# Hybrid attention layer on eight cores: shorter search and tie steps, tie steps ahead of the first masks, four of the eight B score products moved among B's tiles

**Trace summary.** The page is one execution under the profiler, slowest core; times in us unless marked ns, Lnnn a source line. Parts: engine busy times, 40 slices in busy tenths (PEclk is TensorE's granted clock), DMA queues, the critical chain, the costliest instruction groups (busy, mean ns, idle before and its releaser), DMA issues.

```text
span 220.0 us, 3359 instructions; the slowest of 8 cores (218.1 to 220.0 us)
## 1 busy us (share of the span) xinstructions
PE 195.1 (89%) x1122; PEld 166.2 (76%) x1122; DVE 165.7 (75%) x373; ACT 134.4 (61%) x279; POOL 115.8 (53%) x136
## 2 busy tenths in 40 slices
PE   0399999999999999989999999869999959889980
PEld 0299999998888879668788888659999537688750
DVE  4289998773789999999999999956455875844452
ACT  2589979366683868364345166816776778935232
POOL 2224431649456999999999377500424203992010
PEclk9999999999999999999999999979999999999997
DMA  5999997604710573785716600000152200660002
GB/s 86 224 344 250 242 285 220 209 32 131 203 49 1 123 210 102 185 268 150 208 34 191 184 1 1 0 3 0 49 170 70 95 0 0 162 127 3 0 1 95
DMA packets 13681, 25.91 MB, mean 118 GB/s; under 512 B 2272, under 2 KB 3424, under 8 KB 13664
## 3 DMA queue, kind: packets, MB, share of 16 engines
q1 hardware_dynamic: 13664, 25.70, 42.2%
HBM read 25.17 MB, written 0.52 MB: 117 GB/s over the span
## 4 chain that ended last, share of the span: by engine, by line
DVE 42%; PE 40%; issue 5%; ACT 5%; DMA 4%; SPq 1%; POOL 1%; POOLq 0%; DVEq 0%
DVE hits L1343 18%; PE psum L850 8%; PE psum L852 7%; PE psum L851 7%; PE psum L845 5%; PE psum L1044 5%; DVE cand L1371 4%; DMA xraw<-xt 4%; DVE acc L1370 3%; DVE mag L1367 3%; DVE sm L1407 2%; PE psum L1010 2%; ACT sm L714 1%; DVE zb L1489 1%; ACT whi L555 1%
## 5 line engine op out<-in xcount | busy, mean ns | idle before, releaser
L432 POOL TENSOR_TENSOR wlo<-wraw,whi 128x512 fp32r<-128x512 f32 x56 | 71.9, 1315 | 45.3 <-ACT whi L555 43.4
L850 PE MATMUL psum<-whi,uhi 128*128 128x512 f32 (+1 forms) x128 | 50.8, 397 | 1.6 <-POOL wlo L432 1.6
L851 PE MATMUL psum<-wlo,uhi 128*128 128x512 f32 (+1 forms) x128 | 49.0, 383 | 0.0
L852 PE MATMUL psum<-whi,ulo 128*128 128x512 f32 (+1 forms) x128 | 48.9, 382 | 0.0
L555 ACT ACTIVATE whi<-wraw 128x512 fp32r<-128x512 f32 (+1 forms) x62 | 36.4, 624 | 10.0 <-DMA wraw<-wrest 10.0
L1343 DVE TENSOR_SCALAR_CACHE_REDUCE hits<-score,cand 128x1024 uint8<-128x1024 f32 x31 | 39.4, 1270 | 0.0
L850 PEld LDWEIGHTS psum<-whi,uhi 128*128 128x128 f32 x128 | 24.2, 189 | 8.2 <-POOL wlo L432 4.6
L852 PEld LDWEIGHTS psum<-whi,ulo 128*128 128x128 f32 x128 | 24.2, 189 | 4.0
L851 PEld LDWEIGHTS psum<-wlo,uhi 128*128 128x128 f32 x128 | 24.3, 190 | 3.3
L474 POOL TENSOR_TENSOR flo<-fraw,fhi 128x516 fp32r<-128x516 f32 x8 | 10.5, 1313 | 21.5 <-ACT fhi L592 21.5
L1185 DVE TENSOR_TENSOR plo<-psum,phi 128x512 fp32r<-128x512 f32 x16 | 10.8, 690 | 9.7 <-PE psum L852 5.7
(11 more groups left out here) (232 smaller groups left out, 446.3 us busy)
## 6 DMA issues: line engine op xcount, KB each, us to landing
wraw<-wrest SPq DMA_DIRECT2D x56, 256.0 KB, 3.4
xraw<-xt SPq DMA_DIRECT2D x7, 512.0 KB, 8.5
fraw<-wfirst SPq DMA_DIRECT2D x8, 258.0 KB, 6.1
wraw<-wkeys SPq DMA_DIRECT2D x6, 224.0 KB, 9.1
xraw<-xt SPq DMA_DIRECT2D x2, 256.0 KB, 5.7
caus<-caus SPq DMA_DIRECT2D x1, 512.0 KB, 5.0
h<-xrows SPq DMA_DIRECT2D x1, 512.0 KB, 5.6
fgain<-fgain SPq DMA_DIRECT2D x1, 512.0 KB, 7.1
```

The costliest lines, as they stand in the source:

```text
L432: g.tensor_tensor(split_of(c, 1)[:, k, 0:CHUNK_W[c]], raw, hi, ALU.subtract).then_inc(s_wlo, 1)
L850: te.matmul(dst, xh, wh, start=first, stop=False, **kw)
L851: te.matmul(dst, xh, wl, start=False, stop=False, **kw)
L852: return te.matmul(dst, xl, wh, start=False, stop=last, **kw)
```

**Starting point.**

| | before |
|---|---|
| time, median of 2 runs (lowest to highest) | 222.47 us (221.68 to 223.25) |
| profiled execution: its own time, span of its slowest core | 222.11 us, 220.0 us |
| spans of the 8 cores | 218.1 to 220.0 us |
| PE busy, share of the span | 195.1 us, 89% |
| DVE busy | 165.7 us, 75% |
| ACT busy | 134.4 us, 61% |
| POOL busy | 115.8 us, 53% |
| chain that ended last | DVE 42%, PE 40%, issue 5%, ACT 5%, DMA 4% |
| counts of the search, line 1343 | 31 plus the first, 1270 ns each |

**Computes.**

```python
# branch A: 8 heads, dilated windows; branch B: 8 heads over the keys that an indexer selects
index_score = einsum('bqhs,bqh->bqs', relu(sc_idx), iwb)          # (q, 1024)
index_score = where(key_pos <= t, index_score, -inf)
_, sel = lax.top_k(index_score, 256)                              # ties: lower place first
s = einsum('bqhd,bqkd->bqhk', qb, k_sel) * D ** -0.5
p = softmax(where(valid, s, -inf))
o_lat = einsum('bqhk,bqkc->bqhc', p, v_sel)
o_b = einsum('bshc,hcd->bshd', o_lat, w_uv)
y_a = rmsnorm(o_a * silu(za));  y_b = rmsnorm(o_b * silu(zb))
h = h + concatenate([y_a, y_b]) @ w_out
return rmsnorm(h)
```

**Modification.**

- Search: a step loses one small operation (`mag`), from four to three. The bits that a step flips are laid out once ahead of the loop (`flip`).
- Ties: five steps for seven. The last three full-width operations become one; all five now stand ahead of masks 0 and 1.
- Order: heads 8 to 11 have their scores earlier, among A's later heads (A's values later by a place), heads 12 to 15 among the first four tiles of B's first group. The second normalisation of A moves behind the low part of the first of these tiles.
- Place: `pt` lies where the first key pair's parts were, no longer where `phi` is, so B's first high part no longer waits for A's last values.
- Gate: the division of `zb` by the denominators is done by four operations, one per head, with the factor as a scalar for each row, and stands behind tiles 4 and 6 of the first group.

```diff
--- before.py
+++ after.py
@@ -52,6 +52,7 @@
 KT = D // P
 SCALE = HD ** -0.5
 BIG = 1e30
+OUT = 2.0 ** 100
 
 
 INTERVAL = 2 * P
@@ -87,7 +88,7 @@
 LAG_B = 2
 
 
-SCORES_J = {0: 14, 1: 15}
+SCORES_J = {0: 12, 1: 13, 2: 14, 3: 15}
 OUT1_J = 5
 UV_J = 2
 
@@ -134,7 +135,7 @@
 
 
 DUTY_AT = {9: [("clo",)], 20: [("kbT", 0), ("kbT", 1)], 26: [("qa",)]}
-TIE_STEPS = 7
+TIE_STEPS = 5
 
 
 def hybrid_layer(nc, xt, xrows, wfirst, wkeys, wrest, cols, pos, bits, strip_in, caus_in, g_kv_in, g_ik_in,
@@ -181,15 +182,14 @@
         rs_o = sb("rs_o", [P, 1])
         iw = sb("iw", [P, IH])
         bit = sb("bit", [P, 62], I32)
+        flip = sb("flip", [P, 31], I32)
         shift = sb("shift", [P, HEADS])
         denom = sb("denom", [P, HEADS])
         rden = sb("rden", [P, HEADS])
         cnt = sb("cnt", [P, 1])
-        neg = sb("neg", [P, 1])
         negi = sb("negi", [P, 1], I32)
-        sgn = sb("sgn", [P, 1], I32)
-        acc = sb("acc", [P, 1], I32)
-        mag = sb("mag", [P, 1], I32)
+        below = sb("below", [P, 1], I32)
+        drop = sb("drop", [P, 1], I32)
         cand = sb("cand", [P, 1], I32)
         need = sb("need", [P, 1])
         ropeA = sb("ropeA", [P, 2 * T, ROT])
@@ -224,7 +224,7 @@
         ulo = at("ulo", [P, KT, NKA], F32R, U + 24 * K)
         sm = at("sm", [P, HB, SEQ], F32, U)
         sm_a = [at("sm_a01", [P, 2, NKA], F32, W0 + 24 * K), at("sm_a23", [P, 2, NKA], F32, U + 24 * K)]
-        pt = at("pt", [P, 2, NKA], F32, U + 32 * K)
+        pt = [at("pt0", [P, NKA], F32, W0), at("pt1", [P, NKA], F32, W0 + 12 * K)]
         phi = at("phi", [P, NPB, WIDTH], F32R, U + 32 * K)
         plo = at("plo", [P, NPB, WIDTH], F32R, U + 32 * K + NPB * 2 * K)
 
@@ -238,7 +238,7 @@
         ikdup = at("ikdup", [P, T, 2, HD], F32, UT + 10 * K)
         kraw = at("kraw", [P, NKA], F32, UT)
         eq = at("eq", [P, SEQ], BF16, UT + 4 * K)
-        hits = at("hits", [P, SEQ], U8, UT + 4 * K)
+        hits = at("hits", [P, SEQ], U8, UT + 3 * K)
         junk = at("junk", [P, WIDTH], BF16, UT + 4 * K)
         qraw = at("qraw", [P, WIDTH], F32, UT + 6 * K)
         kb = at("kb", [P, T, 2, HD], F32, UT + 10 * K)
@@ -550,7 +549,7 @@
                 if k == 0 and c in CHUNK_BEFORE:
                     act.wait_ge(s_proj, LAST_UNIT[CHUNK_BEFORE[c]] + 1)
                 elif k == 0 and c == C_OUT1:
-                    act.wait_ge(s_sc, HA)
+                    act.wait_ge(s_pv, HA)
                     act.wait_ge(s_tr, USE_AT[("P", HA - 1, 1)] + 1)
                 a.activation(split_of(c, 0)[:, k, 0:CHUNK_W[c]], raw, ACT.Copy).then_inc(s_whi, 1)
 
@@ -729,7 +728,7 @@
             def p_copy(head):
                 if head >= 2:
                     act.wait_ge(s_pv, head - 1)
-                bank_copy(("P", head, 0), pt[:, head % 2, 0:512], tbank(("P", head, 0)))
+                bank_copy(("P", head, 0), pt[head % 2][:, 0:512], tbank(("P", head, 0)))
 
             out0 = STREAM.index(C_OUT0) * STEPS
             p_copy(0)
@@ -742,30 +741,26 @@
             p_copy(3)
             exps(5)
             w_high(out0 + 1)
+            exps(6)
             p_copy(4)
-            exps(6)
+            exps(7)
             p_copy(5)
-            exps(7)
             w_high(out0 + 2)
+            exps(8)
             p_copy(6)
-            exps(8)
             w_high(out0 + 3)
+            exps(9)
             p_copy(7)
-            exps(9)
             w_high(out0 + 4)
             exps(10)
+            exps(11)
             w_high(out0 + 5)
-            exps(11)
-            exps(12)
-            exps(13)
 
             def y_squares(b, src):
                 a.activation(junk[:, :], src, ACT.Square, accum_out=ms_y[:, b:b + 1]).then_inc(s_yss, 1)
 
             def pb_high(gr, j):
                 n = T * gr + j
-                if n == 0:
-                    act.wait_ge(s_pv, HA)
                 if n >= NPB:
                     act.wait_ge(s_pv, HA + n - NPB + 1)
                 part_high(("PB", gr, j), (phi[:, n % NPB, :], tbank(("PB", gr, j))))
@@ -1041,7 +1036,7 @@
                     pe.wait_ge(s_padv, 1)
 
                 for j in range(TA):
-                    ins = te.matmul(values_a(head), pt[:, head % 2, j * P:(j + 1) * P],
+                    ins = te.matmul(values_a(head), pt[head % 2][:, j * P:(j + 1) * P],
                                     va[:, j, head * HD:head * HD + P], start=(j == 0), stop=(j == TA - 1))
                 ins.then_inc(s_pv, 1)
 
@@ -1060,23 +1055,21 @@
             p_turn(2)
             values(1)
             p_turn(3)
+            pair_scores(3)
             values(2)
-            pair_scores(3)
             p_turn(4)
             values(3)
+            scores(8)
             p_turn(5)
             values(4)
-            scores(8)
+            scores(9)
             p_turn(6)
             values(5)
-            scores(9)
+            scores(10)
             p_turn(7)
+            scores(11)
             values(6)
-            scores(10)
             values(7)
-            scores(11)
-            scores(12)
-            scores(13)
 
             def slot_tile(head, j):
 
@@ -1357,43 +1350,40 @@
 
             candf = cand[:, 0:1].bitcast(F32)
             step(count(0.0))
-            v.tensor_scalar(neg[:, :], cnt[:, :], float(TOPK), None, ALU.is_lt)
             step(v.tensor_scalar(negi[:, :], cnt[:, :], float(TOPK), None, ALU.is_lt))
-            step(v.tensor_scalar(sgn[:, :], negi[:, :], 31, None, ALU.logical_shift_left))
-            step(v.tensor_tensor(cand[:, :], sgn[:, :], bit[:, 0:1], ALU.bitwise_or))
+            step(v.tensor_scalar(below[:, :], negi[:, :], 31, 31, ALU.logical_shift_left, ALU.arith_shift_right))
+            v.scalar_tensor_tensor(flip[:, 0:30], bit[:, 0:30], below[:, 0:1], bit[:, 1:31],
+                                   ALU.bitwise_and, ALU.bitwise_xor)
+            v.tensor_tensor(flip[:, 30:31], bit[:, 30:31], below[:, 0:1], ALU.bitwise_and)
+            step(v.tensor_scalar(cand[:, :], below[:, :], 31, bit[:, 0:1], ALU.logical_shift_left, ALU.bitwise_or))
             for b in range(31):
 
-                last = b == 30
-                v.tensor_scalar(mag[:, :], cand[:, :], sgn[:, :] if last else bit[:, b + 1:b + 2], None,
-                                ALU.bitwise_xor)
                 step(count(candf))
-                step(v.tensor_scalar(acc[:, :], cnt[:, :], float(TOPK), neg[:, 0:1], ALU.is_lt, ALU.not_equal))
-                step(v.tensor_scalar((mag if last else cand)[:, :], acc[:, :], bit[:, 31 + b:32 + b], mag[:, 0:1],
-                                     ALU.logical_shift_left, ALU.bitwise_xor))
+                step(v.tensor_scalar(drop[:, :], cnt[:, :], float(TOPK), float(2 ** (30 - b)), ALU.is_lt, ALU.mult))
+                step(v.tensor_scalar(cand[:, :], cand[:, :], drop[:, 0:1], flip[:, b:b + 1],
+                                     ALU.bitwise_xor, ALU.bitwise_xor))
                 for name in DUTY_AT.get(b, ()):
                     duty(name)
-            step(v.tensor_tensor(mag[:, :], mag[:, :], negi[:, :], ALU.add))
-            step(v.tensor_tensor(cand[:, :], mag[:, :], sgn[:, :], ALU.bitwise_or))
+            step(v.tensor_tensor(cand[:, :], cand[:, :], negi[:, :], ALU.add))
+
+            step(v.tensor_scalar(candf, candf, -BIG / 2, None, ALU.max))
 
             def tie_step(n):
 
                 s = score[:, :]
                 if n == 0:
-                    step(v.tensor_scalar(hits[:, :], s, candf, None, ALU.is_gt, ALU.add, accum_out=cnt[:, 0:1]))
-                    step(v.tensor_scalar(need[:, :], cnt[:, :], -1.0, float(TOPK), ALU.mult, ALU.add))
+                    step(v.tensor_scalar(hits[:, :], s, candf, None, ALU.is_le, ALU.add, accum_out=cnt[:, 0:1]))
+                    v.tensor_scalar(need[:, :], cnt[:, :], float(TOPK - SEQ), OUT, ALU.add, ALU.mult)
                 elif n == 1:
-                    step(v.tensor_scalar(eq[:, :], s, candf, None, ALU.is_equal))
+                    step(v.tensor_scalar(eq[:, :], s, candf, OUT, ALU.is_equal, ALU.mult))
                 elif n == 2:
                     dve.wait_ge(s_tr, USE_AT[("kbT", 1)] + 1)
                     step(v.tensor_tensor_scan(rank[:, :], eq[:, :], eq[:, :], 0.0, ALU.add, ALU.max))
                 elif n == 3:
                     step(v.scalar_tensor_tensor(eq[:, :], rank[:, :], need[:, 0:1], eq[:, :], ALU.is_le, ALU.mult))
-                elif n == 4:
-                    step(v.scalar_tensor_tensor(s, s, candf, eq[:, :], ALU.is_gt, ALU.add))
-                elif n == 5:
-                    step(v.tensor_scalar(s, s, BIG, -BIG, ALU.mult, ALU.add))
                 else:
-                    step(v.tensor_tensor(s, s, caus[:, :], ALU.min))
+
+                    step(v.scalar_tensor_tensor(s, hits[:, :], -OUT, eq[:, :], ALU.mult, ALU.add))
 
             def mask(i):
                 dve.wait_ge(s_sc, i + 1)
@@ -1413,7 +1403,7 @@
                 dve.wait_ge(s_tr, USE_AT[name] + 1)
                 if head >= 2:
```

(38 more changed lines are left out.)

**Outcome.** New time over old: 1.0078, so slower.

| | before | after |
|---|---|---|
| time, median (lowest to highest) | 222.64 us (221.68 to 223.49) | 224.79 us (223.19 to 225.67) |
| ratio to before, with 95% interval | | 1.0078 (1.0052 to 1.0105) |
| profiled execution: its own time, span of its slowest core | 222.11, 220.0 us | 224.04, 222.3 us |
| DVE busy | 165.7 us | 161.5 us |
| PE busy | 195.1 us | 196.9 us |

The change makes the kernel 0.8% slower, though DVE has 4 us less to do.

The account below looks back on a forecast made before the run. Until 142.3 us PE was taken as bound by its own projections, not the search. Gains of 2.2 us (gap), 1.7 us (clock) and 2.6 us (B's tiles) summed to 6.5 us, 222.5 to 216.0 us, range 213.6 to 218.8.

Parts of the forecast that it names:

- the 2.6 us to be won in B's tiles: From 170.45 to 195.00 us: earlier B heads, waits filled with scores and a smaller gate division win 2.6 of PE's 4.4 idle us.
- The second step that failed: Ahead of A's first turn: a shorter search and ties cut PE's 2.48 us wait for DVE's query low parts by 2.2 us.
- idle time that costs nothing: Before 142 us: DVE needs only about 2 us of its savings; the other 5 us become DVE idle time.
- the 7.3 us expected: DVE work removed before A's first turn: 4.0 us from 31 search steps, some 3.3 us from the ties.
- The third part: Behind A's first turn, full clock instead of 0.71 gives 1.7 us; in B's tiles, the new order gives 2.6 us.
- a ring: B's first four tiles: masks between low parts wait in a circle with scores and turns, 2 us per tile, about 226.6 us.

**Why the prediction was wrong.**

The prediction was 216.0 us, with 213.6 to 218.8 as its range; the kernel took 224.79 us (224.4 us in the runs from which the differences here are taken), 0.8% slower than before.

The main cause is the gate division in eight pieces, one for each head of B. The prediction said that the division, 1.47 us for one half before, would shrink, and counted that into the 2.6 us to be won in B's tiles. It grew to 1.76 us for the first half and 4.63 us for the second. A piece of 64 columns takes 0.25 us (four in a row 0.74 us) when GpSimd is idle. On the slowest core five of the eight met GpSimd in its row of weight subtractions (six in 7.42 us) and took 0.96 to 1.31 us, each ending 0.04 to 0.06 us after one of the subtractions: each waits for one of them. One operation on 256 columns waits once. TensorE needs the low part behind the pieces, idled 3.62 us for it, and then worked 6.08 us at a granted clock of 0.51. With the division of each half as one operation again, at its new place, the two took 0.42 and 1.22 us, and the kernel 219.94 us, 4.5 us less. Between the slowest cores of the two, the stretch from B's first turn to the first product of its second group differs by 5.6 us (25.6 for 20.1 us): TensorE's waits for low parts make 3.8 us of it (5.4 for 1.6 us), which leaves 1.8 us for the clock. Two cores of the changed kernel agree: with waits of 4.5 and 4.2 us, and a granted clock of 0.57 and 0.87 from 184 to 196 us, they took 25.6 and 23.5 us. In the kernel before, the pieces alone made 222.44 into 226.17 us, of which 2.0 us are lost on every core up to the second group, and the rest where the clock fell behind the wait.

The Trainium skill, page SBUF — State Buffer, section "Who interferes with whom", says that VectorE and GpSimd share a pair of ports as an exclusive lock for a whole instruction, that a tensor_scalar from SBUF to SBUF can take it when its operands qualify, and that an operation with two SBUF inputs contends with GpSimd's reads. The trace agrees: the pieces are such a tensor_scalar, the whole division is one with two SBUF inputs, and both lengthen only beside GpSimd. VectorE's low parts, which read one input from PSUM, took 0.69 us each beside the same subtractions, also as the page has it.

The second step that failed is the start. The prediction treated the time that VectorE wins as idle time that costs nothing, and put 2.2 us of the 2.48 us gap ahead of A's first turn on the gain side. The gap did shrink, to 0.35 us. VectorE won about 8 us for the 7.3 us expected, more in the search (a search step took 1.83 us for 2.00, 5.3 us from the first to the last of the 31 counts where 4.0 us were predicted) and less in the ties (8.3 us for 11.1, or 2.8 us for some 3.3 us). But the scan and the tie steps now ran at 127 to 133 us, over GpSimd's rotation of the queries and key low parts: one subtraction of GpSimd took 2.18 us instead of 0.32 us, ScalarE's copy of the keys waited 2.50 us for the low parts, and TensorE 1.6 us for the copy. On two of the eight cores, the slowest among them, the clock then fell to its lower level for some 3 us; on the other six it stayed up. Counted from an early mark, TensorE's turns of the latent at 74 to 75 us, the last projection ended 3.4 us later than before on the slowest core, and about 2 us later on the six. So the 2.2 us came to nothing: A's first turn stood at most 0.3 us earlier than before on the six cores, and 1.2 and 1.5 us later on the two. With the scan and the last tie steps behind the first masks again, all else changed, the kernel took 222.43 us, 2.0 us less.

The third part, the clock behind the first turn and the new order, held with the division whole. The clock there, 0.71 before, stayed at 1.00, as said. The prediction counted 1.7 us for it and 2.6 us for the new order, 4.3 us together. From A's first turn to the fourth tile of B's second group the slowest core of the kernel before had 28.27 + 21.67 = 49.94 us; with the division whole it is 24.11 + 21.73 = 45.84 us, or 4.1 us less. Before, the clock had fallen on five of the eight cores only, and on one of the other three the same stretch took 48.39 us (144.40 to 192.79 us). So the clock is some 1.5 us of the 4.1 us, and on three cores nothing; the other 2.5 us go to the new order and places, which no run took apart. In B's tiles TensorE's waits for low parts fell from 3.6 to 1.6 us and those for masks rose from 0.4 to 0.8 us, a gain of 1.6 us. The order that the prediction feared as a ring is a gain.

With the division whole and the late tie steps together the kernel took 217.56 us, at a ratio of 0.977 to before (0.9744 to 0.9795). That is inside the range predicted, but it is another kernel than the one predicted: its gap ahead of A's first turn is 1.29 us, so it wins 1.2 of the 2.2 us there, and 4.9 us in all for the 6.5 us of the prediction.

The way to end slower that the prediction named, a ring of masks, scores and turns, didn't come: TensorE waited for masks only once among B's first tiles, 0.83 us. The change ended slower by something that the prediction did not price, work that meets another engine's work.

**What to carry to other kernels.**

Before an operation is cut into small ones, or moved to a time when VectorE is free, look at GpSimd's row at that moment: each small operation between SBUF tiles can wait for a whole GpSimd operation, and here the wait was counted as busy time, not as idle time. A first sign was one operation whose shortest and median durations differed by a factor of four (0.25 and 1.11 us). Time won on an engine that is not the bottleneck still moves its work onto somebody else's.

**What the runs showed of the hardware.**

- In the kernel before with the division in pieces, four operations on 64 columns took 3.88 us and, after a 0.18 us reciprocal, the next four 0.74 us; GpSimd's subtractions had ended in between.
- It goes both ways: VectorE's scan on 1,024 columns (2.43 us) stretched a GpSimd subtraction of 0.32 us to 2.18 us.
- A wait of TensorE of 3.62 us in an otherwise dense stretch was followed by 6.08 us at a granted clock of 0.51. In the kernel with the division whole, whose waits for low parts were 1.0 us at the longest, the clock stayed at 1.00 in that stretch.
- The same wait can end either way. All eight cores of the kernel before waited 2.4 to 2.5 us ahead of A's first turn; behind it the clock fell on five of them (0.71 over 5.81 us on the slowest) and stayed at 1.00 on three.
